# Differential attention: two sets of score banks, work two units ahead, and weights turned by ordinary f32 matmuls with the identity

### What does this kernel compute?

```python
p1 = softmax(einsum('bqhd,bkhd->bhqk', q1, k1) * 32 ** -0.5)
p2 = softmax(einsum('bqhd,bkhd->bhqk', q2, k2) * 32 ** -0.5)
w = p1 - lam * p2
o = einsum('bhqk,bkhd->bqhd', w, v)          # then a norm over each head's 64 features
```

### What does the change do?

- Scores have two sets of three banks, used in turn; the two rows of a unit share the middle bank, and a semaphore orders the two matmuls that write it. Scores of unit u now wait for the exponentials of unit u-2 and are issued two units ahead. Their four matmuls alternate between the two row groups.
- The exponentials have two buffers. The weights are formed in place in one VectorE step, as exponential one plus exponential two times a ratio; the division by the first sum moves to the drain of the values.
- The six tiles are turned by ordinary f32 matmuls with the identity, four and then two through one bank, with the values of the unit before in between. ScalarE makes both copies.
- The values of all blocks share one bank, which is drained once per block; the squares and their sum are taken per block, directly after the drain.

```diff
--- before.py
+++ after.py
@@ -1012,17 +1012,21 @@
     scale = 32 ** -0.5
     keys = S + 2 * P
     units = [(b, h) for b in range(TB) for h in range(4)]
+    pr, wT = (x[:].rearrange("p k n -> p (k n)")[:, 0:n * keys].rearrange("p (u i n) -> p u i n", u=2, n=keys)
+              for x, n in ((core.free, 4), (core.hT, 2)))
     with stage(core, "diff") as s:
-        free = core.free[:].rearrange("p k n -> p (k n)")
-        pr, wt = (free[:, 2 * i * keys:2 * (i + 1) * keys].rearrange("p (a n) -> p a n", a=2) for i in range(2))
-        wT = s.sb("weights_turned", [P, 2, keys])
         o = s.sb("out", [P, TB * 4, 64])
         sq = s.sb("squares", [P, TB * 4, 64])
         ss, rt, ri = (s.sb(x, [P, TB * 4]) for x in ("sum_squares", "root", "inverse_root"))
-        mx, nm, den, rd, lr = (s.sb(x, [P, 2, 2]) for x in ("max", "neg_max", "sums", "inverse", "scaled_inverse"))
-        scored, maxed, exped, weighed, turned, copied_a, copied_v, pved, chain_v, drained, meaned, rooted = (
-            s.sem(x) for x in ("scored", "maxed", "exped", "weighed", "turned", "copied_a", "copied_v", "pved", "chain_v",
-                               "drained", "meaned", "rooted"))
+        mx, nm = (s.sb(x, [P, 2, 2]) for x in ("max", "neg_max"))
+        den, rd, ratio = s.sb("sums", [P, 2, TB * 4]), s.sb("inverse", [P, 4]), s.sb("ratio", [P, 2, 2])
+        scored, maxed, exped, weighed, turned, copied, pved, chain_v, drained, meaned, rooted, shared = (
+            s.sem(x) for x in ("scored", "maxed", "exped", "weighed", "turned", "copied", "pved", "chain_v",
+                               "drained", "meaned", "rooted", "shared_bank"))
+
+        def scores(u):
+
+            return PS[:, 3 * (u % 2):3 * (u % 2) + 3, :].rearrange("p a n -> p (a n)")
 
         @s.block.sync
         def _(sp):
@@ -1032,69 +1036,77 @@
         def _(pe):
             def score(u):
                 b, h = units[u]
-                for i in range(2):
+                if u >= 2:
+                    pe.wait_ge(exped, 2 * (u - 1))
+                at = 3 * (u % 2)
+                for i, bank, c0, k0, n in ((0, 1, 0, S, 2 * P), (1, 2, 0, 2 * P, S), (0, 0, 0, 0, S), (1, 1, 2 * P, 0, 2 * P)):
+                    part = slice(64 * (h % 2) + 32 * i, 64 * (h % 2) + 32 * i + 32)
+                    if i and bank == 1:
+                        pe.wait_ge(shared, u + 1)
+                    mm = nc.tensor.matmul(PS[:, at + bank, c0:c0 + n], qT[part, h // 2, b * P:(b + 1) * P], kT[part, h // 2, k0:k0 + n],
+                                          start=True, stop=True, tile_position=(64 * (h % 2) + 32 * i, 0))
+                    if not i and bank == 1:
+                        mm.then_inc(shared, 1)
+                mm.then_inc(scored, 1)
+
+            def turn_weights(u, n0, n1):
+                if n0:
+                    pe.wait_ge(copied, 2 * u + 1)
+                else:
+                    pe.wait_ge(weighed, u + 1)
                     if u:
-                        pe.wait_ge(exped, 2 * (u - 1) + i + 1)
-                    part = slice(64 * (h % 2) + 32 * i, 64 * (h % 2) + 32 * i + 32)
-                    q = qT[part, h // 2, b * P:(b + 1) * P]
-                    pos = (64 * (h % 2) + 32 * i, 0)
-                    nc.tensor.matmul(PS[:, 2 * i, :], q, kT[part, h // 2, 0:S], start=True, stop=True, tile_position=pos)
-                    nc.tensor.matmul(PS[:, 2 * i + 1, 0:2 * P], q, kT[part, h // 2, S:keys], start=True, stop=True,
-                                     tile_position=pos).then_inc(scored, 1)
-
-            def turn_weights(u):
-                pe.wait_ge(weighed, u + 1)
-                if u >= 1:
-                    pe.wait_ge(copied_a, u)
-                    pe.wait_ge(copied_v, u)
-                for i in range(6):
-                    mm = nc.tensor.transpose(PS[:, 4 + i // 4, (i % 4) * P:(i % 4 + 1) * P],
-                                             wt[:, u % 2, i * P:(i + 1) * P], core.ident)
+                        pe.wait_ge(copied, 2 * u)
+                for n in range(n0, n1):
+                    mm = nc.tensor.matmul(PS[:, 6, (n - n0) * P:(n - n0 + 1) * P], pr[:, u % 2, 0, n * P:(n + 1) * P], core.ident,
+                                          start=True, stop=True)
                 mm.then_inc(turned, 1)
 
             def values(u):
                 b, h = units[u]
-                pe.wait_ge(copied_a, u + 1)
-                pe.wait_ge(copied_v, u + 1)
-                if h == 0 and b >= 2:
-                    pe.wait_ge(drained, b - 1)
+                pe.wait_ge(copied, 2 * u + 2)
+                if h == 0 and b:
+                    pe.wait_ge(drained, b)
                 for i in range(6):
                     if i < TB:
                         val = proj[:, i, OFF["cv"] + 64 * h:OFF["cv"] + 64 * h + 64]
                     else:
                         val = projc[:, i - TB, 512 + 64 * h:512 + 64 * h + 64]
-                    mm = nc.tensor.matmul(PS[:, 6 + b % 2, 64 * h:64 * h + 64], wT[:, u % 2, i * P:(i + 1) * P], val,
+                    mm = nc.tensor.matmul(PS[:, 7, 64 * h:64 * h + 64], wT[:, u % 2, 0, i * P:(i + 1) * P], val,
                                           start=i == 0, stop=i == 5)
                 mm.then_inc(pved, 1)
 
             score(0)
+            score(1)
             for u in range(len(units)):
-                if u + 1 < len(units):
-                    score(u + 1)
-                turn_weights(u)
+                if u + 2 < len(units):
+                    score(u + 2)
+                turn_weights(u, 0, 4)
                 if u:
                     values(u - 1)
+                turn_weights(u, 4, 6)
             values(len(units) - 1)
 
         @s.block.scalar
         def _(act):
-            def copy(u):
-                act.wait_ge(turned, u + 1)
+            def exps(u):
+                act.wait_ge(maxed, u + 1)
+                if u >= 2:
+                    act.wait_ge(turned, 2 * (u - 1))
+                for i in range(2):
+                    nc.scalar.activation(pr[:, u % 2, i, :], scores(u)[:, i * keys:(i + 1) * keys], ACT.Exp, bias=nm[:, u % 2, i:i + 1],
+                                         scale=scale, accum_out=den[:, i, u:u + 1]).then_inc(exped, 1)
+
+            exps(0)
+            exps(1)
+            for u in range(len(units)):
+                act.wait_ge(turned, 2 * u + 1)
                 if u >= 2:
                     act.wait_ge(pved, u - 1)
-                nc.scalar.copy(wT[:, u % 2, 0:4 * P], PS[:, 4, :]).then_inc(copied_a, 1)
-
-            for u in range(len(units)):
-                act.wait_ge(maxed, u + 1)
-                if u:
-                    act.wait_ge(weighed, u)
-                for i in range(2):
-                    flat = PS[:, 2 * i:2 * i + 2, :].rearrange("p a n -> p (a n)")[:, 0:keys]
-                    nc.scalar.activation(pr[:, i, :], flat, ACT.Exp, bias=nm[:, u % 2, i:i + 1], scale=scale,
-                                         accum_out=den[:, u % 2, i:i + 1]).then_inc(exped, 1)
-                if u:
-                    copy(u - 1)
-            copy(len(units) - 1)
+                nc.scalar.copy(wT[:, u % 2, 0, 0:4 * P], PS[:, 6, :]).then_inc(copied, 1)
+                if u + 2 < len(units):
+                    exps(u + 2)
+                act.wait_ge(turned, 2 * u + 2)
+                nc.scalar.copy(wT[:, u % 2, 0, 4 * P:keys], PS[:, 6, 0:2 * P]).then_inc(copied, 1)
             act.wait_ge(meaned, 1)
             nc.scalar.activation(rt[:], ss[:], ACT.Sqrt).then_inc(rooted, 1)
 
@@ -1102,39 +1114,43 @@
         def _(v):
             link = Chain(v, chain_v)
 
-            def copy(u):
-                v.wait_ge(turned, u + 1)
+            def top(u):
+                v.wait_ge(scored, u + 1)
+                link(nc.vector.tensor_reduce(mx[:, u % 2, :], scores(u).rearrange("p (i n) -> p i n", i=2), AX.X, ALU.max))
                 if u >= 2:
-                    v.wait_ge(pved, u - 1)
-                nc.vector.tensor_copy(wT[:, u % 2, 4 * P:keys], PS[:, 5, 0:2 * P]).then_inc(copied_v, 1)
+                    v.wait_ge(exped, 2 * (u - 1))
+                nc.vector.tensor_scalar(nm[:, u % 2, :], mx[:, u % 2, :], -scale, None, ALU.mult).then_inc(maxed, 1)
+
+            def weigh(u):
+                v.wait_ge(exped, 2 * (u + 1))
+                link(nc.vector.reciprocal(ratio[:, u % 2, 0:1], den[:, 1, u:u + 1]))
+                link(nc.vector.scalar_tensor_tensor(ratio[:, u % 2, 1:2], ratio[:, u % 2, 0:1], lam[:, 0:1], den[:, 0, u:u + 1],
+                                                    ALU.mult, ALU.mult))
+                nc.vector.scalar_tensor_tensor(pr[:, u % 2, 0, :], pr[:, u % 2, 1, :], ratio[:, u % 2, 1:2], pr[:, u % 2, 0, :],
+                                               ALU.mult, ALU.add).then_inc(weighed, 1)
 
             def drain(b):
+                link(nc.vector.reciprocal(rd[:], den[:, 0, 4 * b:4 * b + 4]))
                 v.wait_ge(pved, 4 * (b + 1))
```

(34 more changed lines are left out.)

### What did one profiled run look like?

How to read it: one execution, slowest core, us unless ns; L and a number is a source line. 1 busy time by engine, 2 the same in 40 slices (tenths; PEclk the granted TensorE clock), 3 DMA queues, 4 the chain that set the end, 5 groups by cost and what they waited for, 6 DMA issues and landing times. The chain is left out here.

```text
span 3184.5 us, 30649 instructions
## 1 busy us (share of the span) xinstructions
PE 2620.1 (82%) x11785; PEld 2115.3 (66%) x11785; DVE 1460.8 (46%) x1892; ACT 1086.5 (34%) x1399; POOL 212.6 (7%) x208
## 2 busy tenths in 40 slices
PE   4779997489992959879678998989875796789988
PEld 1554776468772846667567887777775675678876
DVE  1325564468885253634335552203476343355522
ACT  2211432157773223523324442132333233244421
POOL 0011000100001000000000000041254000000000
PEclk8889857689996965989889999999766898899999
DMA  4226500379993210014013332222100140123322
GB/s 172 68 91 238 177 1 14 134 289 392 392 392 130 87 44 2 1 64 131 33 37 84 93 106 73 76 90 81 68 1 1 57 139 33 45 76 100 99 73 86
DMA packets 249317, 339.86 MB, mean 107 GB/s; under 512 B 14304, under 2 KB 125672, under 8 KB 249192
## 3 DMA queue, kind: packets, MB, share of 16 engines
q1 hardware_dynamic: 242208, 315.27, 29.6%
q10 hardware_dynamic: 4680, 14.49, 1.2%
q0 software_dynamic: 2304, 8.39, 0.7%
HBM read 305.60 MB, written 32.51 MB: 106 GB/s over the span
## 5 line engine op out<-in xcount | busy, mean ns | idle before, releaser
L147 DVE TENSOR_TENSOR weight_slots_rounded<-weight_slots,weight_slots_rounded 128x2048 fp32r<-128x2048 f32 (+1 forms) x131 | 292.8, 2243 | 680.8 <-ACT weight_slots_rounded L137 680.7
L383 PE MATMUL psum<-weight_slots_rounded,features_high_rounded 128*128 128x512 f32 (+1 forms) x1600 | 496.2, 393 | 46.1 <-PEq L192 35.4
L137 ACT CAST weight_slots_rounded<-weight_slots 128x2048 fp32r<-128x2048 f32 (+1 forms) x146 | 272.0, 1871 | 732.3 <-DMA weight_slots<-in_ffn_w_down 184.7
L2143 PE MATMUL psum<-features_high_rounded,weight_slots_rounded 128*128 128x512 f32 x1408 | 438.1, 392 | 1.5 <-PEq L192 1.5
L383 PEld LDWEIGHTS psum<-weight_slots_rounded,features_high_rounded 128*128 128x128 f32 x1600 | 304.7, 192 | 109.8 <-issue 47.9
L383 PE MATMUL psum<-weight_slots_rounded,features_low_rounded 128*128 128x512 f32 (+1 forms) x800 | 313.3, 392 | 0.0
L2143 PEld LDWEIGHTS psum<-features_high_rounded,weight_slots_rounded 128*128 128x128 f32 x1408 | 266.9, 190 | 58.1 <-issue 2.0
L2143 PE MATMUL psum<-features_low_rounded,weight_slots_rounded 128*128 128x512 f32 x704 | 276.2, 392 | 0.0
L1422 DVE TENSOR_TENSOR weight_slots_rounded<-weight_slots,experts_weights_high 128x2048 fp32r<-128x2048 f32 x102 | 232.5, 2291 | 53.5 <-ACT experts_weights_high L1355 52.5
L383 PE MATMUL psum<-weight_slots_rounded,ffn_hidden_high 128*128 128x512 f32 x704 | 223.4, 398 | 19.3 <-PEq L192 19.3
L1355 ACT CAST experts_weights_high<-weight_slots 128x2048 fp32r<-128x2048 f32 x102 | 194.2, 1907 | 83.9 <-PE psum L1293 25.1
(11 more groups left out here) (559 smaller groups left out, 4122.7 us busy)
## 6 DMA issues: line engine op xcount, KB each, us to landing
weight_slots<-in_ffn_w_up SPq DMA_DIRECT2D x88, 512.0 KB, 5.2
weight_slots<-in_w_gate SPq DMA_DIRECT2D x34, 1024.0 KB, 9.7
weight_slots<-in_w_up SPq DMA_DIRECT2D x34, 1024.0 KB, 9.8
weight_slots<-in_w_down SPq DMA_DIRECT2D x34, 1024.0 KB, 8.7
weight_slots<-in_w_ada SPq DMA_DIRECT2D x24, 1024.0 KB, 8.9
weight_slots<-in_ffn_w_down SPq DMA_DIRECT2D x20, 1024.0 KB, 5.0
weight_slots<-in_xa_w_kv SPq DMA_DIRECT2D x16, 1024.0 KB, 5.2
weight_slots<-in_hgrn_w_in SPq DMA_DIRECT2D x16, 1024.0 KB, 5.3
```

The costliest lines, as they stand in the source:

```text
L137: self.nc.scalar.copy(self.hi(n, shape), self.raw(n, shape)).then_inc(self.rounded, 1)
L147: eng.tensor_tensor(self.lo(n, shape), self.raw(n, shape), self.hi(n, shape).bitcast(F32), ALU.subtract).then_inc(self.split, 1)
L383: mm = nc.tensor.matmul(core.PS[:, 4 * half + b, 0:cols], a, wt, start=k == 0 and i == 0, stop=k == last_k and i == 2)
L2143: mm = nc.tensor.matmul(bank(m, g), wt, a[:, k, :], start=k == 0 and x == 0, stop=k == KT - 1 and x == 2)
```

### How long did it take before?

| | |
|---|---|
| time, median of 3 | 3186.34 us |
| the profiled execution's own time | 3186.26 us |
| span of its profile | 3184.5 us |
| mean granted TensorE clock over the span | 0.868 |
| stage of differential attention in the trace | 379.3 us to about 504 us |
| both exponentials of one unit on ScalarE, start to end (L1093) | 1.76 us |
| copy of four turned tiles on ScalarE (L1085), of two on VectorE (L1109) | 582 ns, 424 ns mean |
| maxima of one unit (L1119) | 1757 ns mean |
| first and second step of the weights (L1130, L1131) | 620 ns, 1018 ns mean |
| squares of the whole output, their sum (L1136, L1137) | 1225 ns, 1220 ns |

### What did the forecast say?

TensorE at 1.2 GHz was taken to bound the changed stage: units of 7.8 us add 14 us, less about 1 us at the start and 1.5 us at the end, +12 us in sum. Predicted 3198 us, 80% range 3150 to 3206 us.

### Faster or slower?

New time over old: 1.0101, so slower.

The changed kernel takes 3217.81 us (median of 4 runs, 3213.09 to 3220.84), the kernel before 3184.24 us in the same comparison. The ratio is 1.0101, 95% interval 1.0089 to 1.0113: slower by 33.6 us.

The account below looks back on a forecast made before the run.

Parts of the forecast that it names:

- TensorE bounds the stage at the low clock: Changed stage: TensorE is the limit at 1.2 GHz (granted 0.50), busy 10.00 of 10 us; a unit goes from 6.88 to 7.8 us.
- The turns grow by 1.3 us per unit: Six tile turns per unit: ordinary f32 matmuls need twelve passes at 0.22 us, 2.6 us, 1.3 us more than transposes.
- The interleaved scores take 2.6 us instead of 2.96 us: Four score matmuls per unit: alternating order lets the two row groups overlap better, 2.6 us in place of 2.96 us.
- The start of the stage saves about 1 us: Start of the changed stage: about 1 us gained, set against the longer units.
- The end of the stage saves 1.5 us: End of the changed stage: 1.5 us gained, as squares and their sum (1.2 us each) are taken group by group.
- The clock stays low: Changed stage: granted clock likeliest stays at 0.50, as in a stage of similar small matmuls busy 20.00 of 20 us.
- the strongest rival of the forecast: Changed stage: dense 128-column matmuls lift the clock to 2.4 GHz in most of it, 3152 us; chance of faster 0.40.
- A unit of about 5 us at the high clock: Unit under the rival: 3.9 us of TensorE work plus waits, about 5 us, 30 us less over the stage.

### Why the direction was right and the size wrong

The forecast was 3198 us, 12 us slower; the changed kernel took 3217.8 us, 33.6 us slower. The main cause of the loss is the second pass of the ordinary f32 matmul, paid at 1.2 GHz on an engine that was already full. The changed kernel with only the transposes put back takes 3194.7 us instead of 3217.8 us: 23 of the 33.6 us. That pass was in the forecast. The forecast fell short because a unit took 8.28 us and not 7.8 us (about 7.7 us over 16 units), because the waits for the drain of the single bank of values (6.2 us) were put at nothing, and because of some 6 us outside the stage.

- **TensorE bounds the stage at the low clock: right.** It was busy 10.00 of 10 us at a granted 0.50 before and after, wherever it did not wait, and a unit grew from 6.88 to 8.28 us when passes were added. Working two units ahead brought next to nothing in the steady part: with the transposes back, the unit is 6.79 us.
- **The turns grow by 1.3 us per unit: too small.** The first step that failed. Six more passes at 0.22 us were counted; the turns took 1.87 + 1.10 = 2.97 us instead of 1.33 us, 1.64 us more. The values, which are now between the two parts, took 0.14 us less. Net 1.5 us instead of 1.3 us, 3 us over 16 units.
- **The interleaved scores take 2.6 us instead of 2.96 us: wrong.** They took 2.86 us, so 0.1 us was saved and not 0.36 us. Over 16 units that is 4 us of the miss. With the two points above, the unit came to 8.28 us where 7.8 us was forecast. There was nothing left to overlap: in the kernel before, the trace has all four records of 512 columns (from 433.28 us) ahead of those of 256 (from 435.15 us), so both row groups ran side by side already. One after another, the eight passes would take about 5.2 us by an estimate from this case (matmuls of 128 rows and 512 columns took 13.97 / 32 = 0.44 us per record at 1.00, so about 0.87 us at 0.50, half of that for 256). Even the 0.1 us is not due to the new order of the scores: with the old order and the ordinary matmuls, cut in the same way, the scores took 2.86 us too.
- **Nothing was put down for the single bank of values: a missed term.** It is drained once per block, behind a maximum and a weighting on VectorE, and the next block's first values wait for it: three waits, 6.2 us. With the transposes put back they were 9.1 us, and that kernel's stage was 4.7 us longer than before; how the rest of the 10.7 us by which it stays above the kernel before comes about is not shown. It is VectorE's order that costs here and not its load: in the first of these waits it had stood idle for 4.95 us, the last 3.9 us of them with the block's values done, before the maximum that it takes ahead of the drain. A drain ahead of that maximum, with nothing else moved, was not tried.
- **The start of the stage saves about 1 us: right.** The waits in the first units fell from 4.7 us to 2.5 + 0.7 = 3.2 us.
- **The end of the stage saves 1.5 us: right in itself.** Ahead of the stage behind it TensorE stood 5.5 us instead of 7.0 us. But the last two units have no scores left to fill the waits for ScalarE's exponentials and copies (2.38, 0.55 and 0.46 us, together 3.4 us, where 2.13 us stood before).
- **The clock stays low: right, but the reason was thin.** I had said that scores of 32 rows and values of 64 columns leave most of the array idle in both kernels. The trace has the values as 128*128 with 64 columns streamed, which is no idle array, and the runs show that the order decides as well. With the ordinary matmuls put into the kernel before, twelve passes in a row, the clock rose to 1.00 in parts of the stage, one unit took 5.98 us there and one 8.18 us at 0.50, and the kernel was as fast as before (3185.3 us against 3184.0 us). With the same passes cut into eight and four around the values, it stayed at 0.50 but for one short rise, and took 3210.5 us. The changed kernel has that cut. With its twelve passes in one stretch, and the scores, the copies and VectorE's order moved along with them, the clock rose there too, and it took 3195.6 us. So the strongest rival of the forecast, that stretches of 128-column matmuls lift the clock to 2.4 GHz, was a real mechanism, and all runs agree with the changed kernel having shut it out by its own order. Even where it worked it won nothing against the kernel before. That 0.50 was forecast for this stage was in part luck, as the cut was no part of the reason.
- **A unit of about 5 us at the high clock, in that rival: too hopeful.** With one set of score banks such units took 5.9 to 6.2 us, with waits of the scores for exponentials and of the turns for the weights. With two sets and the turns in one stretch, a unit wholly at 1.00 took 450.75 - 444.38 = 6.37 us, 1.98 us of it a wait of the scores for the copies. Such waits stood ahead of each fall of the clock; that they cause the falls is not shown.

The cold start of the stage is not what keeps these two kernels at 0.50. Matmuls that nobody reads, put ahead of and between the first scores, held the clock at 1.00 up to the first units of both kernels. It was back at 0.50 within some ten us, at the first waits, and the kernels took 3225.7 us and 3206.7 us (one run each); whether the mix would hold the high clock without such waits is not shown.

The Trainium skill, "TensorE: Matmul & The Clock Gate", section "What's actually happening", says that the default state is throttled and that activity releases the throttle. This case's traces agree with the first part (in the kernel before, TensorE was busy for only 6.53 of the 10 us from 380 us on, and the clock fell to 0.50 there), and show that a busy engine is not enough for the second: TensorE was busy 10.00 of 10 us for 80 us, from 400 to 480 us, at 0.50. The Trainium skill, "Perfetto Trace Analysis", section "Transposes", asks for the transpose instead of a standard matmul wherever data is transposed. In the changed kernel that is worth 23 us; in the kernel before, where the matmuls came in one stretch, it was worth nothing that could be measured (ratio 1.0002).

What stays open: the profile's 31.5 us are 25.7 us in the stage and 1 us ahead of it; the other 5 us lie behind it, where the code is the same. Some of it is the clock coming up later (in the output projection the first five us from 551 us on were at 0.66, while before it was at 1.00 from its first matmul): from the start of the next stage to the first matmul behind that projection the lag grew from 26.7 to 28.7 us. Further on it moved between about 24 and 31.6 us, both down and up, in stages that are the same in both kernels, so the rest of the 5 us can't be put down to the change. What property of the twelve passes in a row lifts the clock was not isolated either. It is not that transposes can't: in the kernel before, two stages later, 32 transposes ran in a row from 516.96 to 522.2 us, and the clock was at 0.50 from 518 to 520 us and at 0.94 from 520 to 522 us.

### What carries over to other kernels?

Where TensorE is full at the low clock, every pass added to it is paid in full, and buffers that let the other engines work ahead buy next to nothing; count passes before banks. If ordinary matmuls are used for transposes to bring the clock up, keep them in one stretch and check the granted clock over the stage; here the best case was a draw. If banks are moved from the output to the scores, count the wait for the drain at each turn of the output bank, and look at what the draining engine does first. Before putting a gain on a new order of matmuls, look at the order in which the trace has them started already.

### What I had not expected of the hardware

- The order of the same matmuls sets the clock: with twelve f32 passes of 128 columns in a row it rose from 0.50 to 1.00 four times in a stage that otherwise stayed at 0.50; with eight and four of them, and twelve passes of 64 columns between, it rose once. 25 us lie between the two.
- A clock that toggles can cost nothing and bring nothing: units of 5.9 to 8.2 us added up to a stage of 123.2 us, where units of 6.88 us took 124.8 us before.
- A change from one kind of pass to another costs time: the same twelve turning passes took 432.19 - 429.46 = 2.73 us in one stretch and 2.97 us when cut, of which the values between them gave 0.14 us back.
- Matmuls of two row groups overlapped although the program issued them row after row: the scores took 2.96 us where one after another they would take about 5.2 us (the estimate above).
